# A layer norm between two feed-forward stages, centred on the mean of six of its eight tiles

### What is the reference?

```python
# first block, its end
y = (jax.nn.silu(a) * val) @ w_down[l]
x = _layer_norm(alpha * x + (1.0 + g2) * y, ln2_g[l], ln2_b[l])
...
# second block, its begin
h = jnp.concatenate([meta, x], axis=1)
h = h + 0.5 * swiglu(rmsnorm(h, ffn1_norm[l]), ffn1_w_gate[l], ffn1_w_up[l], ffn1_w_down[l])
```

### Which lines change?

The mean of tiles 0 to 5 is formed by one matmul placed between the last products of `up1`. Each tile is centred on it as soon as it is there (tile 0 ahead of the residual of tile 6, tiles 1 to 6 behind it, tile 7 after the last product), into a buffer `XC` that shares its memory with `H_hi`. As the provisional mean times six is the sum of six tiles, the scalar is -8/6 on a matmul that divides by 1024. ScalarE squares the centred tiles. TensorE sums the squares in three groups of 32 columns, and from the centred tiles 6 and 7 forms the distance to the true mean twice: in 32 columns, for the variance, and in 128, which ScalarE copies into `DEV`. GpSimd takes `DEV` off all eight tiles, and the scaling of each tile waits for that. The variance is the mean square less the squared distance, in two more column steps. The split of the second weight chunk of `up2` on ScalarE moves from ahead of the squares to between the seventh and the eighth. Some semaphores are merged.

```diff
             def centred(self, k):
-                return N1[:, k, 0:self.tok] if self.center and self.number else self.src(k)
+                return XC[:, k, 0:self.tok] if self.center and self.number else self.src(k)
...
             first_sums("up1")
+            recentre(LN_2)     # GpSimd: wait shift_copied; 8 x tensor_tensor(XC[k], XC[k], DEV, subtract) -> recentred
             first_sums("up2")
...
+            def provisional_mean(n):
+                pe.wait_ge(sem("presummed"), PRESUMMED["down1"] + 5)
+                mm(PS[:, 1, :], inv_d[:, :], presum(), start=True, stop=True).then_inc(n.sem("mean"), 1)
...
             def column_norm(n, after):        # TensorE
-                pe.wait_ge(sem("presummed"), PRESUMMED["down1"] + KT - 2)
-                mm(PS[:, 1, :], inv_d[:, :], presum(), start=True, stop=False)
-                wait_src(pe, n, KT - 1)
-                last = mm(PS[:, 1, :], inv_d[:, :], n.src(KT - 1), start=False, stop=True)
-                last.then_inc(n.sem("mean"), 1)
+                def square(k):
+                    pe.wait_ge(*n.reach("squared", k + 1))
+                    r = 32 * (k % 3)
+                    return mm(PS[r:r + 32, 7, :], inv_d[:, 0:32], SQ[:, k, 0:SEQ], start=k < 3, stop=k >= KT - 3, skip_group_check=True)
+                def shift(k):
+                    pe.wait_ge(*n.reach("centred", k + 1))
+                    mm(PS[3 * 32:P, 7, :], inv_d[:, 0:32], n.centred(k), start=k == KT - 2, stop=k == KT - 1, skip_group_check=True)
+                    return mm(PS[:, 3, :], inv_d[:, :], n.centred(k), start=k == KT - 2, stop=k == KT - 1)
+                for k in range(KT - 2):
+                    square(k)
+                shift(KT - 2)
+                square(KT - 2)
+                shift(KT - 1).then_inc(n.sem("mean"), 1)
+                square(KT - 1).then_inc(n.sem("variance"), 1)
...
                 for q in (2, 3):
                     begin(q)
-                    last = products(q, 0, 0, size)
+                    first = size
+                    if name == "up1" and part == 2 and q == 3:
+                        first = 6
+                        products(q, 0, 0, first)
+                        provisional_mean(LN_2)
+                    last = products(q, 0, first % size, size)
...
             def column_norm(n, after_tile):   # ScalarE
                 for k in range(KT):
+                    if k == KT - 1:
+                        ffn_split("up2", 1)
                     act.wait_ge(*n.reach("centred", k + 1))
                     activate(SQ[:, k, 0:SEQ], n.centred(k), ACT.Square).then_inc(n.sem("squared"), 1)
+                act.wait_ge(*n.reach("mean", 2))
+                activate(DEV[:, 0:SEQ], PS[:, 3, :], ACT.Copy).then_inc(sem("shift_copied"), 1)
...
             up_first("up1")
-            ffn_split("up2", 1)
...
+            def centre(n, k):                 # VectorE
+                if k == 0:
+                    dve.wait_ge(*n.reach("mean", 1))
+                if k >= KT - 2:
+                    wait_src(dve, n, k)
+                vector.scalar_tensor_tensor(out=n.centred(k), in0=PS[:, 1, :], scalar=-KT / (KT - 2), in1=n.src(k), op0=ALU.mult, op1=ALU.add
+                                            ).then_inc(n.sem("centred"), 1)
             def column_norm(n, after_tile):
-                dve.wait_ge(*n.reach("mean", 1))
-                for k in range(KT):
-                    vector.tensor_tensor(n.centred(k), n.src(k), PS[:, 1, :], ALU.subtract).then_inc(n.sem("centred"), 1)
+                centre(n, KT - 1)
                 second = At(st["up2"].c + 1)
                 low_half(second, 0)
-                column_rows(n, ST[0:HEAD, :])
-                column_total("two", SC)
+                dve.wait_ge(*n.reach("variance", 1))
+                vector.tensor_copy(ST[:, :], PS[:, 7, :]).then_inc(sem("norm_rows"), 1)
+                dve.wait_ge(sem("norm_turned"), TURNS["two"] + 1)
...
+                column(vector.tensor_copy(SC[:, C_MEAN:C_POWER + 1, :], sums), 1)
+                column(vector.scalar_tensor_tensor(out=shift, in0=shift, scalar=-1.0, in1=shift, op0=ALU.mult, op1=ALU.mult), 2)
+                column(vector.tensor_tensor(first, first, SC[:, C_VAR1:C_POWER + 1, :], ALU.add), 3)
+                column(vector.tensor_tensor(SC[:, C_VAR1, :], SC[:, C_MEAN, :], SC[:, C_CROSS, :], ALU.add), 4)
                 column_inverse(n, SC)
                 low_half(second, 1).then_inc(w_lo, 1)
                 dve.wait_ge(sem("norm_spread"), SPREADS["two"] + 1)
                 for k in range(KT):
+                    dve.wait_ge(sem("recentred"), k + 1)
                     vector.scalar_tensor_tensor(out=N2[:, k, 0:SEQ], in0=n.centred(k), scalar=n.gain(k), in1=PS[:, 7, :],
...
                 n = len(FFN) - 1              # VectorE, end of up1
+                centre(LN_2, 0)
                 dve.wait_ge(sem("down_six"), 1)
                 down_tile(name, n, 0, modv1("g2"), SEQ, META)
-                add_to_presum(KT - 2)
+                for k in range(1, KT - 1):
+                    centre(LN_2, k)
                 used(At(s.c + n))
                 down_tile(name, n, 1, modv1("g2"), SEQ, META)
```

More of the change, by code:

```diff
@@ L104 @@
 PAIR_BETWEEN = (0, 2, 4, 6)
-PRESUMMED = {"in": 0, "out1": 4, "down1": 9, "down3": 15}
+PRESUMMED = {"in": 0, "out1": 4, "down1": 9, "down3": 14}
 TURNS = {"in": 0, "pair": 1, "two": 2}
@@ L216, in build_program @@
         X = sb("X", [P, KT, TOK], FP32)
+        with ExitStack() as over:
+            XC = sb("XC", [P, KT, TOK], FP32, over)
         H_hi = sb("H_hi", [P, KT, TOK], F32R)
@@ L458, in count @@
             def count(self, what):
+                if self.number == 3 and what == "mean":
+                    return 2
                 if self.number in (1, 2):
@@ L815, in first_sums, with recentre @@
                                    ).then_inc(summed_at(name, n)[0], 16)
+            def recentre(n):
+                pool.wait_ge(sem("shift_copied"), 1)
+                for k in range(KT):
+                    nc.gpsimd.tensor_tensor(n.centred(k), n.centred(k), DEV[:, 0:SEQ], ALU.subtract).then_inc(sem("recentred"), 1)
             first_sums("up1")
+            recentre(LN_2)
             first_sums("up2")
@@ L1152, in pair_up @@
                 ffn_rest("up1", SEQ, META)
+            def provisional_mean(n):
+                pe.wait_ge(sem("presummed"), PRESUMMED["down1"] + 5)
+                mm(PS[:, 1, :], inv_d[:, :], presum(), start=True, stop=True).then_inc(n.sem("mean"), 1)
             def column_norm(n, after):
-                pe.wait_ge(sem("presummed"), PRESUMMED["down1"] + KT - 2)
-                mm(PS[:, 1, :], inv_d[:, :], presum(), start=True, stop=False)
-                wait_src(pe, n, KT - 1)
-                last = mm(PS[:, 1, :], inv_d[:, :], n.src(KT - 1), start=False, stop=True)
-                last.then_inc(n.sem("mean"), 1)
+                def square(k):
[12 more added lines that the diff above has]
+                square(KT - 1).then_inc(n.sem("variance"), 1)
                 for g in range(2):
                     pe.wait_ge(psum_free[g], after[g])
-                column_sums(n, "two", ST[0:HEAD, :], SC)
+                keep_clock(0, 2)
+                pe.wait_ge(sem("norm_rows"), TURNS["two"] + 1)
+                for blk in range(NB):
+                    last = nc.tensor.transpose(PS[:, 5, blk * P:(blk + 1) * P], ST[:, blk * P:(blk + 1) * P], ident)
+                last.then_inc(sem("norm_turned"), 1)
+                keep_clock(0, 2)
+                pe.wait_ge(sem("norm_column"), COLUMNS["two"] + 5)
+                spread(SC).then_inc(sem("norm_spread"), 1)
+                keep_clock(0, 12)
             def column_sums(n, where, rows, cols):
@@ L1171, in column_sums @@
                 last.then_inc(n.sem("variance"), 1)
-                bank, waits = {"in": (3, (3, 6, 5)), "two": (0, (2, 2, 12))}[where]
-                if where == "in":
-                    pe.wait_ge(sem("const_loaded"), 48)
+                bank, waits = 3, (3, 6, 5)
+                pe.wait_ge(sem("const_loaded"), 48)
                 keep_clock(bank, waits[0])
@@ L1828, in back_softplus @@
                 act.wait_ge(sem("gate_parts"), 5)
-                activate(TB[:, :, :], TB[:, :, :], ACT.Exp, scale=-1.0).then_inc(sem("gate_curve"), 1)
-                act.wait_ge(sem("gate_curve"), 3)
-                activate(TB[:, :, :], TB[:, :, :], ACT.Ln, bias=one[:, :]).then_inc(sem("gate_curve"), 1)
+                activate(TB[:, :, :], TB[:, :, :], ACT.Exp, scale=-1.0).then_inc(sem("act_step"), 1)
+                act.wait_ge(sem("act_step"), 6)
+                activate(TB[:, :, :], TB[:, :, :], ACT.Ln, bias=one[:, :]).then_inc(sem("act_step"), 1)
             def back_decays():
@@ L2160, in column_norm @@
                 for k in range(KT):
+                    if k == KT - 1:
+                        ffn_split("up2", 1)
```

(40 more changed lines are left out.)

### What did one profiled run look like?

The page is one execution under the profiler, slowest core; times in us unless marked ns, Lnnn a source line. Parts: engine busy times, 40 slices in busy tenths (PEclk is TensorE's granted clock), DMA queues, the critical chain, the costliest instruction groups (busy, mean ns, idle before and its releaser), DMA issues.

```text
span 1885.4 us, 27499 instructions
## 1 busy us (share of the span) xinstructions
PE 1857.4 (99%) x11675; PEld 1606.1 (85%) x11675; DVE 1225.5 (65%) x1499; ACT 821.8 (44%) x1154; POOL 99.5 (5%) x105
## 2 busy tenths in 40 slices
PE   8999999999999999999999999999999999999998
PEld 3788878877888888799999999888778878998998
DVE  8676743458657567586794784764454567695784
ACT  4544543336445345264452444554333344352442
POOL 0021000002000000000100100000000000110100
PEclk9999999999999999999999999999999999999999
DMA  8454423221244343222543433211122233544441
GB/s 337 153 189 156 157 75 128 89 89 67 74 123 123 99 120 95 90 79 75 133 129 101 126 111 113 86 50 46 68 90 90 90 95 95 135 113 122 119 119 66
DMA packets 66344, 208.12 MB, mean 110 GB/s; under 512 B 4512, under 2 KB 32704, under 8 KB 51376
## 3 DMA queue, kind: packets, MB, share of 16 engines
q1 hardware_dynamic: 36656, 173.55, 26.9%
q0 software_dynamic: 29568, 32.84, 8.6%
HBM read 204.27 MB, written 2.10 MB: 109 GB/s over the span
## 4 chain that ended last, share of the span: by engine, by line
PE 93%; DVE 4%; ACT 2%; issue 1%; DMA 0%; POOL 0%; DVEq 0%; ACTq 0%; POOLq 0%
PE PS L833 91%; PE PS L1000 1%; DVE W_lo L2310 1%; ACT W_hi L1678 0%; DVE N L2972 0%; DVE N L2967 0%; DVE T L3050 0%; DVE N L2931 0%; DVE N L2962 0%; DMA X<-in_xT 0%; PE PS L1292 0%; PE PS L1291 0%; DVE SQ L2847 0%; ACT F L1678 0%; DVE T L3159 0%
## 5 line engine op out<-in xcount | busy, mean ns | idle before, releaser
L1678 ACT ACTIVATE W_hi<-W_raw 128x2048 fp32r<-128x2048 f32 (+3 forms) x158 | 290.0, 1837 | 358.6 <-PE PS L833 335.5
L833 PE MATMUL PS<-H_hi,W_hi 128*128 128x512 f32 (+2 forms) x1296 | 427.9, 345 | 4.9 <-POOL H_lo L801 2.4
L833 PE MATMUL PS<-H_lo,W_hi 128*128 128x512 f32 (+2 forms) x1296 | 425.7, 343 | 0.0
L833 PE MATMUL PS<-H_hi,W_lo 128*128 128x512 f32 (+2 forms) x1272 | 422.9, 347 | 0.0
L2310 DVE TENSOR_TENSOR W_lo<-W_raw,W_hi 128x2048 fp32r<-128x2048 f32 (+2 forms) x106 | 234.6, 2213 | 102.3 <-ACT W_hi L1678 102.1
L833 PEld LDWEIGHTS PS<-H_hi,W_hi 128*128 128x128 f32 x1296 | 236.1, 188 | 40.2 <-issue 4.4
L833 PEld LDWEIGHTS PS<-H_lo,W_hi 128*128 128x128 f32 x1296 | 235.6, 188 | 30.2 <-issue 0.7
L833 PEld LDWEIGHTS PS<-H_hi,W_lo 128*128 128x128 f32 x1272 | 231.9, 188 | 28.9 <-issue 0.7
L833 PE MATMUL PS<-G_hi,W_hi 128*128 128x264 f32 (+2 forms) x736 | 215.6, 332 | 0.7 <-DVE W_lo L2310 0.6
L833 PE MATMUL PS<-G_lo,W_hi 128*128 128x264 f32 (+2 forms) x736 | 216.1, 333 | 0.0
L833 PE MATMUL PS<-G_hi,W_lo 128*128 128x264 f32 (+2 forms) x736 | 215.6, 332 | 0.0
(11 more groups left out here) (363 smaller groups left out, 3460.3 us busy)
## 6 DMA issues: line engine op xcount, KB each, us to landing
W_raw<-in_wts SPq DMA_DIRECT2D x116, 1024.0 KB, 4.8
ring<-in_wada POOLq DMA_DIRECT2D x32, 512.0 KB, 3.8
W_raw<-in_wdown SPq DMA_DIRECT2D x12, 1024.0 KB, 5.1
W_raw<-in_wts POOLq DMA_DIRECT2D x45, 256.0 KB, 4.5
W_raw<-in_wdown SPq DMA_DIRECT2D x12, 768.0 KB, 4.3
W_raw<-in_wdown SPq DMA_DIRECT2D x12, 640.0 KB, 4.1
A_high<-in_wada SPq DMA_DIRECT2D x6, 1024.0 KB, 18.5
W_raw<-in_wdown SPq DMA_DIRECT2D x12, 384.0 KB, 4.6
```

Source lines behind the costliest of these rows:

```text
L833: return nc.tensor.matmul(*a, **kw)
L1678: return nc.scalar.activation(*a, **kw)
```

### How fast was the old version?

| what | before |
|---|---|
| median of three runs | 1887.11 us |
| the profiled execution's own time | 1887.22 us |
| its span in the trace | 1885.4 us |
| PE busy | 1857.4 us (99%) |
| DVE busy | 1225.5 us (65%) |
| ACT busy | 821.8 us (44%) |
| POOL busy | 99.5 us (5%) |
| granted TensorE clock | 0.999 |

### What was expected?

The norm's chain, not the products, was taken to set the end: row copy 2.5 us earlier, less 0.6 us for column steps and turn, a gain of 1.9 us, to 1885.1 us, range 1882.9 to 1887.7.

### Did it help?

The edit hardly moved the run time (+0.13%).

The changed kernel takes 1889.51 us (median of 22 runs, 1888.93 to 1890.26), the kernel before 1886.76 us (22 runs, 1886.40 to 1887.61; the 1887.11 given at the start is the median of the first three): 2.75 us more, a ratio of 1.0013 with a 95% interval of 1.0007 to 1.0019. The profiled execution of the changed kernel took 1889.45 us, with a span of 1887.4 us and a mean granted clock of 0.996.

A forecast was written before the change was run, and what follows sets the result against it.

The forecast's parts named there:

- the chain of the norm, and not the products, sets the end: Around the change: TensorE has no products of weights from 793.9 to 809 us, and each norm step waits for the last.
- centring and squaring of seven tiles fit beside the last products: Centring and squaring of seven tiles run beside the last eight products of tile 7, which leave VectorE time for them.
- The sums of squares ending near 799.8, set by TensorE: Behind the products: six rounds of sums on TensorE, 5.1 us, end last at about 799.8; row copy 2.5 us earlier.
- Two further column steps and a wider turn give back 0.6 us: In the norm's chain, two further column steps and a wider turn cost 0.6 us of the gain.
- That GpSimd stays off the path: GpSimd's distance subtractions at 1.43 us a tile: ready from 801.1 to 811.1 us, before scaling asks at 803.8 to 813.
- The rival in the prediction: GpSimd slower beside VectorE, 2.2 us a tile: last tile at 817.3, some 4 us late, about 1889 us; no separate chance.

### Why was the prediction wrong?

The prediction was a gain of 1.9 us, to 1885.1 us (from 1887.11 the sum gives 1885.2); measured was a loss of 2.75. The main cause of the loss is that GpSimd's eight subtractions run beside VectorE instructions that take two operands from SBUF, and hold them up: without the subtractions, and with all else changed, the kernel took 1885.61 us against 1889.51. (The two were not timed side by side; the kernel before was at 1887.15 us beside the first and at 1886.76 beside the second.)

- **That the chain of the norm, and not the products, sets the end held.** After the change the chain of waits passes through the column steps (the small steps that turn the sums into the root) and the spread of the inverse; the first product of weights of the next stage starts at 811.66 us instead of 808.98.
- **That centring and squaring of seven tiles fit beside the last products held.** Six of the seven were centred from 789.39 to 793.06 us, inside the products, and the one matmul put among the products took 1.02 us.
- **The sums of squares ending near 799.8, set by TensorE, held in kind and was a little short.** They ended at 800.17, and the row copy behind them came 2.1 us earlier than before where 2.5 were forecast. Six rounds of sums at 0.85 us had been reckoned, 5.1 us; TensorE needed 5.99, from 794.18 on, and the last round alone took 1.04. The products ended some 0.3 us earlier than reckoned and hid part of that.
- **"Two further column steps and a wider turn give back 0.6 us" failed, and it decided the sign.** (The turn is the transposition of the sums into columns.) From the start of the row copy to the first scaling the kernel before needs 3.40 us, the changed one 7.43. The 4.03 us more are 2.84 in the column steps, 0.92 in the spread at the lower clock, 0.20 in the wider turn and 0.07 between the root and the spread. With GpSimd's subtractions left out that stretch is 4.08 us, 0.7 over before, of which 0.40 are the column steps: the 0.6 was nearly right for VectorE alone. The prediction gave no row for it, and in the kernel before GpSimd's busy time from 780 to 812 us is 0, so no row there could show such steps beside it.
- **That GpSimd stays off the path failed in a way that the prediction had not looked for.** Its results were in time: all but one of the subtractions took 1.26 to 1.27 us, less than the 1.43 allowed, and scaling did not wait for them. (The forecast's own times leave GpSimd 1.9 to 2.7 us ahead of the scaling, not the little more than a microsecond that it speaks of.) GpSimd was on the path through VectorE. The rival in the prediction had GpSimd slowed by VectorE and the scaling waiting for it, at about 1889 us. That the time came out near that is luck: the harm went the other way.
- **A cost left out: the clock.** While VectorE was held up, TensorE had no work for 3.4 us and came back at a granted clock of 0.50, 1.2 GHz. The spread and the matmuls of constants behind it, which stand ahead of the first product, lost 0.9 and 1.7 us. With more of those matmuls put into the hole the clock stayed at 1.00 and the kernel took 1888.56 us, so this consequence is worth about 1 us. Behind the spread TensorE had no gap up to the first product at 811.66 us, while the first tile's low part was there at 811.32: in the end it was the slow matmuls of constants that the product waited for.

The prediction gave 0.82 to a time within 0.2% of before, and the ratio of 1.0013 is within it. That is no merit of its sum, which had the sign wrong.

Two runs show which instructions are held up. With the same three steps taking at most one operand from SBUF they took 0.16 to 0.17 us beside a busy GpSimd, and the kernel took 1887.54 us, level with the kernel before (1887.15 us). What was still lost, 1.9 us against the kernel without subtractions, lay mainly in the low parts of the tiles, which read two tensors from SBUF (1.86 instead of 0.77 us for the second one). And the kernel before, with eight such subtractions on GpSimd and the scaling's waits for them added and nothing else, went from 1887.15 to 1889.44 us.

The trace of before could mislead here. In an earlier norm of the same kernel GpSimd subtracts from 433.40 to 434.67 us while VectorE scales tiles in the usual 0.74 to 0.75 us:

```profile
433.36 0.75 DVE L2972 SCALAR_TENSOR_TENSOR N<-N,mod,PS 128x512 f32<-128x512 f32 x1
...
433.40 1.27 POOL L801 TENSOR_TENSOR H_lo<-N,H_hi 128x512 fp32r<-128x512 f32 x1 [152.14 <-ACT N L1678]
```

But those scalings take one of their tensors from PSUM, and so do those of the changed norm, which stayed as fast beside GpSimd (2.06 us for three, before 2.07). The Trainium skill, "SBUF — State Buffer", section "Who interferes with whom", says that a VectorE instruction with two SBUF inputs contends with a GpSimd instruction that reads SBUF, and that one with at most one SBUF input, outside the 2-port perf modes, does not. The same page of the Trainium skill, section "SBUF: two separate sides", says that whichever of the two starts first gets the shared ports for its whole instruction. The traces agree on all three: 1.19 us against 0.17 for the same step with GpSimd idle, 0.17 again with one operand moved to PSUM, and the other way round a GpSimd subtraction of 2.25 us instead of 1.26 where VectorE's low half of the weights was ahead of it.

Not tried: GpSimd starting behind the column steps, and the distance taken off by another engine. Whether the change without the collision is faster than before stays open: without the subtractions the ratio to before is 0.9992, with an interval of 0.9983 to 1.0001, and that kernel does less work than the norm needs.

### What carries over to other kernels?

Before work moves to GpSimd because it is idle, list the VectorE instructions that will run beside it and count the tensor operands that each takes from SBUF; every one with two may wait for a whole GpSimd instruction, and in a chain of tiny dependent steps each step can pay that anew. A row that shows GpSimd and VectorE side by side in peace speaks only for its own operands. Where a chain must run beside GpSimd, reading one operand from PSUM takes a step out of the collision.

### What did the runs show of the hardware that was not expected?

- The hold-up stands inside the length of the VectorE instruction, not in its idle time: a step on 8 elements a partition lasts 1.19 us with no idle time before it, so the list of idle times doesn't show it.
- A held-up instruction got in between two GpSimd subtractions and did not have to wait for all that were queued: three steps in a row each ended 0.02 us after one of them. It can miss the gap: in the kernel whose small steps read PSUM, the low part of the second tile began at 808.52 us, 0.07 before the end of one subtraction, and ended at 810.38, 0.56 behind the end of the next.
- The lower clock also came in the kernel before with the subtractions added, behind a much shorter wait than the 3.4 us of the changed kernel: TensorE had waited 1.32 us ahead of the spread, which then took 2.08 us, and the stretch from 805.5 to 807.6 us was granted 0.50 (1.2 GHz).
